# Retention's values centred through their weights, and four norms' column sums as two fp32r products

## The diff under test

Two parts. First, a matrix of ones in fp32r (`ones_r`) is made once. In the four norms that go through `opening`, ACT rounds `ssum` into `sum_hi` (in the place of `sq`), DVE subtracts to make `sum_lo` (in the place of `ssum`), and PE sums both by fp32r products with `ones_r` into one PSUM group. Second, PE turns the values with the plain transposes that it uses elsewhere; `centre` goes. In its place DVE takes the mean over the 128 outputs of each row from the raw value weights, in place in `w_raw`, two tiles for each pass, and POOL waits for that (`w_centred`) before it splits these tiles. POOL's loop over the weight tiles is cut in three for it, with the same order of tiles. Some semaphores are merged: the tap weights' load is counted on `vec_loaded`, the decay's on `diffs_loaded` (so ACT's exponential of it waits for all four small loads), and the swaps of retention on those of the attention.

```diff
+        ones_r = rm.take("ones_r", [P, P], F32R)
...
+        sum_lo, sum_hi = (Region(nc, (at, at + 4 * KB)).take(name, [P, T], F32R)
+                          for name, at in (("sum_lo", free0), ("sum_hi", free0 + 4 * KB)))
...
-        centre = rr.take("centre", [P, P])
+        w_mean = rr.take("w_mean", [P, 2 * RET_HEADS, KT])
...
# POOL
-            with n.loop(pool, (MLP_AT - W_TILES["conv_in"]) // 2 - 1, w_loaded0=16, w_loaded1=16, lin_done0=1,
+            with n.loop(pool, (RET_AT - W_TILES["conv_in"]) // 2 - 1, w_loaded0=16, w_loaded1=16, lin_done0=1,
                         lin_done1=1, w_rounded=2):
+                split_weights(0)
+                split_weights(1)
+            for pair in range(W_TILES["ret"] // 2):
+                for q in range(2):
+                    if pair % 3 == 1:
+                        pool.wait_ge(S["w_centred"], pair // 3 * 2 + q + 1)
+                    split_weights(q)
+            with n.loop(pool, (MLP_AT - RET_END) // 2, w_loaded0=16, w_loaded1=16, lin_done0=1, lin_done1=1,
+                        w_rounded=2):
                 split_weights(0)
                 split_weights(1)
...
# PE
+            def split_stats():
+                n.next("ssum_added", KT)
+                pe.wait_ge(S["sum_split"], n.next("sum_split"))
+                b = take_cd()
+                for i, part in enumerate((sum_hi, sum_lo)):
+                    op = column_sums(part, ones_r, b, i == 0, i == 1)
+                op.then_inc(S["stats_done"], 1)
...
-                norm_stats()
+                split_stats()
...
-            def centred_turn(v):
...
+            def value_turn(v):
+                turn(lambda c: chunk(v, c), BLOCKS)[1].then_inc(S["v_turned"], 1)
...
-                centred_turn(v_in[0])
+                value_turn(v_in[0])
...
-                centred_turn(v_in[1])
+                value_turn(v_in[1])
...
# ACT
+            def round_sum():
+                act.wait_ge(S["ssum_added"], n.now("ssum_added"))
+                act.copy(sum_hi[:, :], ssum[:, :]).then_inc(S["sum_hi"], 1)
...
-            act.dma_start(dw_sb[:, :, :], dw).then_inc(S["dw_loaded"], 16)
+            act.wait_ge(S["ones_loaded"], 16)
+            act.copy(ones_r[:, :], ones[:, :])
+            act.dma_start(dw_sb[:, :, :], dw).then_inc(S["vec_loaded"], 16)
...
+                round_sum()
                 norm_stats()
...
-            act.dma_start(lg[:, 0:2, :], decay).then_inc(S["decay_loaded"], 16)
+            act.dma_start(lg[:, 0:2, :], decay).then_inc(S["diffs_loaded"], 16)
...
-            act.wait_ge(S["decay_loaded"], 16)
+            act.wait_ge(S["diffs_loaded"], 4 * 16)
...
# DVE
+            def split_sum():
+                after("sum_hi")
+                dve.tensor_tensor(sum_lo[:, :], ssum[:, :], sum_hi[:, :].bitcast(F32),
+                                  ALU.subtract).then_inc(S["sum_split"], 1)
...
             def gated_side(name, h, side_sb):
+                split_sum()
                 clear_sum()
...
+            split_sum()
             for dst in (qT, kT):
                 step(dve.memset(dst[:, :], 0.0))
...
+            split_sum()
             step(dve.memset(raw[0][:, :, :], 0.0))
...
             def decay_args():
-                dve.scalar_tensor_tensor(centre[:, :], ones[:, :], -1.0 / P, ident[:, :], ALU.mult,
-                                         ALU.add).then_inc(S["centre_ready"], 1)
...
+            def centre_weights(i):
+                for q in range(2):
+                    mean = w_mean[:, 2 * i + q, :]
+                    dve.wait_ge(S[f"w_loaded{q}"], 16 * ((RET_AT + 6 * i) // 2 + 2))
+                    step(dve.tensor_reduce(mean, w_raw[q][:, :, :], AX.X, ALU.add))
+                    dve.scalar_tensor_tensor(w_raw[q][:, :, :], mean.unsqueeze(2).to_broadcast([P, KT, P]), -1.0 / P,
+                                             w_raw[q][:, :, :], ALU.mult, ALU.add).then_inc(S["w_centred"], 1)
+            centre_weights(0)
             for i in range(RET_HEADS // 2):
...
                     evacuate(rqT[:, :], 0)
+                    centre_weights(i + 1)
                 for h in range(2):
                     finish(h)
```

More of the change, by code:

```diff
@@ L1576, in conv_pass @@
                 gate(c - 1)
-            act.wait_ge(S["dw_loaded"], 16)
+            act.wait_ge(S["vec_loaded"], 2 * 16)
             round_weights(0)
@@ L2014, in _ @@
                 act.wait_ge(S[f"ab_free{b}"], n.now(f"ab_free{b}"))
-                swap_halves("rq_swapped", qs, rqT)
+                swap_halves("q_swapped", qs, rqT)
                 after_ab()
-                swap_halves("rk_swapped", r_m1[0], rkT)
+                swap_halves("k_swapped", r_m1[0], rkT)
                 pass_ab(2)
@@ L2345, in _ @@
                 step(dve.memset(ypad[u][:, 0:PAD], 0.0))
-            dve.wait_ge(S["dw_loaded"], 16)
+            dve.wait_ge(S["vec_loaded"], 2 * 16)
             next_cd()
@@ L2877, in decay_args @@
                     dve.tensor_copy(lg[high, 3, e::2], lg[high, 1, 1 - e::2])
-                after("diffs_loaded", 3 * 16)
+                after("diffs_loaded", 4 * 16)
                 apart, toward = steps[:, 0:P], steps[:, P:2 * P]
@@ L2902, in turned_pair @@
                     after(name, 4 * 16)
-                    if name == "rq_swapped":
+                    if name == "q_swapped":
                         after("rot_loaded", 32)
@@ L2951, in _ @@
                     decay_args()
-                turned_pair("rq_swapped", rqT, qs, "rq_ready")
+                turned_pair("q_swapped", rqT, qs, "rq_ready")
                 evacuate(mix[:, i * 2 + PAIRS, :], 0)
-                turned_pair("rk_swapped", rkT, r_m1[0], "rk_ready")
+                turned_pair("k_swapped", rkT, r_m1[0], "rk_ready")
                 evacuate(mix[:, i * 2 + 1 + PAIRS, :], 1)
```

## What the kernel has to compute

```python
def rms_norm(x, g):
    y = x32 * lax.rsqrt(jnp.mean(x32 * x32, axis=-1, keepdims=True) + EPS)
    return y * g

# retention, 4 heads, key width 64, value width 128, seq 1024
rv = r_v.reshape(bsz, seq, RET_HEADS, RET_V_DIM)
ret = bidirectional_retention(rq, rk, rv, ...)        # linear in rv
ret = head_group_norm(ret, gain)                      # (y - mean(y)) * rsqrt(var(y) + EPS), over the 128 of a head
x = x + concat(na_out, silu(r_g) * ret) @ w_out
```

## Baseline

| | |
|---|---|
| time of 3 runs, median (lowest to highest) | 2423.76 us (2423.67 to 2424.69) |
| span of the profiled execution, first to last instruction | 2422.7 us |
| its own time beside the span | not shown on the page; the runs' median is 1.06 us above the span |
| busy share of PE / DVE / ACT / POOL | 98% / 67% / 44% / 39% |
| mean granted TensorE clock | 0.997 of full |

### Its profile

One profiled execution on the slowest core, in us unless ns is written; L12 is line 12 of the kernel. 1 busy time (PEld: TensorE's weight loads), 2 busy tenths in 40 slices (PEclk: granted clock), 3 DMA queues, 4 the chain that ended last, 5 costly groups with the idle time before them and its releaser, 6 DMA issues.

```text
span 2422.7 us, 31585 instructions
## 1 busy us (share of the span) xinstructions
PE 2373.7 (98%) x11548; PEld 1870.4 (77%) x11548; DVE 1617.2 (67%) x2013; ACT 1066.1 (44%) x1630; POOL 942.1 (39%) x528
## 2 busy tenths in 40 slices
PE   9999999999999999999999999999999999999997
PEld 6888648887777777777787777788877888788885
DVE  6999874467647466475856555455688777638985
ACT  5556572235545545456432333223353444444334
POOL 2899912332222222222233111212345455465553
PEclk9999999999999999999999999999999999999999
DMA  3111142221111111111132111221126666876773
GB/s 137 44 43 52 65 182 109 78 87 60 45 40 41 41 40 44 41 40 41 40 100 70 44 41 33 81 78 36 52 113 158 149 159 156 231 293 233 274 250 122
DMA packets 112228, 238.76 MB, mean 99 GB/s; under 512 B 42472, under 2 KB 45416, under 8 KB 112104
## 3 DMA queue, kind: packets, MB, share of 16 engines
q1 hardware_dynamic: 73152, 216.28, 27.8%
q10 hardware_dynamic: 38952, 20.76, 3.9%
HBM read 184.44 MB, written 46.27 MB: 95 GB/s over the span
## 4 chain that ended last, share of the span: by engine, by line
PE 82%; DVE 7%; POOL 3%; ACT 3%; issue 3%; DMA 1%; ACTq 0%; SPq 0%; DVEq 0%; POOLq 0%
PE ps_A L873 24%; PE ps_B L873 23%; PE ps_B L1373 8%; PE ps_A L1373 7%; PE ps_C L1373 4%; PE ps_D L1373 2%; POOL ta L795 1%; PE ps_C L893 1%; PE ps_B L966 1%; PE ps_B L1119 1%; PE ps_C L1011 1%; POOL accp L795 1%; PE ps_D L1011 1%; PE ps_D L1104 1%; PE ps_D L1092 1%
## 5 line engine op out<-in xcount | busy, mean ns | idle before, releaser
L769 POOL CAST w_hi<-w_raw 128x1024 fp32r<-128x1024 f32 x98 | 107.9, 1101 | 1090.4 <-issue 475.9
L762 POOL TENSOR_TENSOR w_lo<-w_raw,w_hi 128x1024 fp32r<-128x1024 f32 x124 | 304.4, 2456 | 50.1 <-ACT w_hi L1513 42.2
L838 POOL TENSOR_TENSOR down_w_lo<-d_raw,down_w_hi 128x512 fp32r<-128x512 f32 x112 | 178.2, 1612 | 141.8 <-ACT down_w_hi L2210 141.8
L873 PE MATMUL ps_A<-HA_hi,w_hi 128*128 128x512 f32 x640 | 201.6, 396 | 4.7 <-POOL w_lo L762 2.2
L873 PE MATMUL ps_B<-HA_hi,w_hi 128*128 128x512 f32 x640 | 202.4, 397 | 2.5 <-POOL w_lo L762 1.5
L873 PE MATMUL ps_A<-HA_lo,w_hi 128*128 128x512 f32 x640 | 197.6, 390 | 0.0
L873 PE MATMUL ps_B<-HA_lo,w_hi 128*128 128x512 f32 x640 | 197.4, 390 | 0.0
L873 PE MATMUL ps_A<-HA_hi,w_lo 128*128 128x512 f32 x640 | 197.3, 390 | 0.0
L873 PE MATMUL ps_B<-HA_hi,w_lo 128*128 128x512 f32 x640 | 197.3, 389 | 0.0
L873 PEld LDWEIGHTS ps_A<-HA_hi,w_hi 128*128 128x128 f32 x640 | 117.1, 188 | 30.8 <-issue 5.0
L873 PEld LDWEIGHTS ps_A<-HA_lo,w_hi 128*128 128x128 f32 x640 | 120.1, 188 | 25.6
(11 more groups left out here) (489 smaller groups left out, 5926.6 us busy)
## 6 DMA issues: line engine op xcount, KB each, us to landing
w_raw<-w_dram SPq DMA_DIRECT2D x124, 512.0 KB, 3.3
d_raw<-w_dram SPq DMA_DIRECT2D x64, 512.0 KB, 4.5
t_raw<-u_dram SPq DMA_DIRECT2D x56, 512.0 KB, 5.7
a_raw<-w_dram SPq DMA_DIRECT2D x32, 512.0 KB, 7.7
u_dram<-b SPq DMA_DIRECT2D x56, 256.0 KB, 4.9
u_dram<-t SPq DMA_DIRECT2D x48, 256.0 KB, 7.0
X<-x_dram SPq DMA_DIRECT2D x16, 512.0 KB, 6.8
d_raw<-w_dram SPq DMA_DIRECT2D x32, 256.0 KB, 3.0
```

Of the source, the lines that this page charges most:

```text
L762: pool.tensor_tensor(w_lo[q][:, :, :], w_raw[q][:, :, :], w_hi[q][:, :, :].bitcast(F32), ALU.subtract).then_inc(S[f"w_ready{q}"], 1)
L769: pool.tensor_copy(w_hi[q][:, :, :], w_raw[q][:, :, :]).then_inc(S["w_rounded"], 1)
L838: pool.tensor_tensor(lo[:, :, :], d_raw[i % 3][:, down_parts(x), :], hi[:, :, :].bitcast(F32), ALU.subtract).then_inc(S["down_split"], 1)
L873: op = pe.matmul(AB[b][:, cols], wt[:, w0 + k, :], act[:, k, cols], start=(first and k == ks[0] and step == 0), stop=(last and k == ks[-1] ...
```

## A guess before measuring

PE, busy 98% of the span, bounds the kernel. Norms +1.4, first pair +3.1 and second pair -1.84 gave +2.7 us on the 2422.7 span, 2425.4, plus 1.06: 2426.4 us, range 2422.3 to 2431.0.

## Measured

About level: a run takes 0.25% more time than it did.

After the change the kernel took 2430.50 us, median of 7 runs (2427.51 to 2434.67), against 2423.76 us before (7 runs, 2421.92 to 2424.78): a ratio of 1.0025, 95% interval 1.0016 to 1.0035. That is slower, by 6.7 us. The profiled execution after took 2427.92 us with a span of 2426.1 us, 3.4 us over the span before; it is one of the quicker of the seven. Both distances need explaining: the 3.4 us that a trace shows, and the 3.3 us more of the median.

What follows compares the result with a forecast made beforehand.

Steps and rivals of the forecast that it cites:

- the part that I had left to the clock and to late keys: Outcomes nearly all past 2428.6 us, from PE clock falls in new gaps or late first-pair keys; chance 0.32.
- my own signs of being wrong: A reduction far from 1.2 us, low clock behind a new gap, or decay tables ending less than 2.7 us later.
- Norms: Four column sums: norms 1 and 3 together -1.38, norm 2 +1.3, norm 4 +1.45; in all +1.4 us.
- that case: Norms 2 and 4 if DVE's subtraction beats POOL's cast: PE waits 1.60 us, less 0.69 saved, +0.91.
- First value tile: First retention pair: centring delays POOL's split, so PE waits 3.6 us, or 4.9 if DVE's second subtraction gets the port.
- The step that failed: Retention's decay load, waiting with three others on one semaphore, lies inside the delay already counted; cost nothing.
- Keys: First pair: decay tables end 4 us later, keys ready at 1563.8, key turn 4.0 us later; pair +3.1 (1.2 to 5.2).
- by the same: First pair: the rotation's start and end move by the decay tables' delay, 4 us (bounds 2.7 and 6).
- The clock: Rival: PE's clock falls in new gaps, mostly hidden behind the value tile, elsewhere 1.7 us each; 0.32 with late keys.
- Second pair: Second retention pair: centring hidden before PE needs the third value tile, so both turns save, -1.84 us.
- The median above the span: Whole kernel: the median stands 1.06 us above the profiled span, and the same is added after the change.
- only the PE work counts: Rival: splits and centrings early everywhere, PE saves 6.4 us, 2417.3; decided at the first value tile; chance 0.04.

Runs made afterwards that it cites:

- Own semaphore: The change with the decay transfer counted on vec_loaded, so Exp no longer waits for the three step transfers: 2427.88 us, ratio 1.0017 to the kernel before.
- early place: The change with the first two value tiles centred between the seventh and eighth output copies, not behind the eighth: 2429.53 us, 1.0022 to the kernel before.
- the filled wait: The change with 20 throwaway products on PE ahead of the first value tile: 2427.13 us, 1.0013 to the kernel before.
- the key wait filled: Both repairs (earlier centring, separate decay semaphore), only norms 1 and 3 split, plus eight throwaway products before the first key turn: 2419.93 us, 0.9985 to the kernel before.
- early + own: The change with centring before the last output copy and the decay transfer on a separate semaphore, all four norms split: 2422.23 us, 0.9997 to the kernel before.
- the one with norms 1 and 3: The change with earlier centring and a separate decay semaphore, norms 2 and 4 back to one float32 product: 2420.36 us, 0.9987 to the kernel before.
- the one with no norms: The change with earlier centring and a separate decay semaphore, all four norms back to one float32 product: 2421.13 us, 0.9989 to the kernel before.

## Looking back

### Why the prediction was right and wrong

The forecast was 2426.4 us, a loss of 2.7; measured were 6.7 by the medians and 3.4 by the profiled spans. The sign and the places were right; the size was short, and one part that I had costed at nothing was a cause. The time lies in the range, but above the forecast's own bounds (2424 to 2428.6), in the part that I had left to the clock and to late keys. That it lies inside is in part luck: the range wasn't drawn for the semaphore, and one of my own signs of being wrong, a low clock behind a new gap, did come. The 3.4 us in turn are flattered by the 1.5 us of the MLP's clock: up to the second pair the trace is 4.63 us late.

*Norms.* Forecast +1.4, in the trace +1.14. Norms 1 and 3 were hidden: -0.86 (0.08 of it ahead of the sums) and -0.78 (-0.69 each forecast). At norm 4 DVE went first, +0.90 against the 0.91 of that case; POOL's cast paid, 2.10 us for 1.04, as at norm 2. Norm 2 cost +0.90 at once, +0.16 at the key sums and +0.82 in small steps up to norm 3, +1.88 in all (1.3 forecast, bounds 0.7 to 2.4). The last two belong to it: between norms 2 and 3 the seven kernels with norm 2 split fell back 0.9 to 1.1 us against the kernel before, the five without 0.0 to 0.2. That it goes by DVE's queue, as forecast for the key sums, is argued, not shown.

*First value tile.* Wait 4.59 us (3.6 to 4.9 forecast, the upper case: DVE's second centring went first and POOL's subtraction paid). Reductions 1.22 us (1.23 forecast).

*The step that failed.* "The decay table's load now waits with three others on one semaphore, inside the delay counted above", and with it "Nothing here is on the chain, and I cost it at nothing". In the profiled execution it was indeed almost inside: Exp's result came at 1539.8, DVE was free for it at 1539.6. But it was a floor of its own. It held with the centring out of the way (4.85 us of wait), and without any centring (4.10 us in the execution profiled, whose time is that of the upper 5 of 12 runs). Own semaphore and early place together took 8.3 us off the change; either alone 2.6 or 1.0. In the change's own trace its share is small: with the own semaphore and the late place the first pair still costs 5.10 us of 5.33. What took that pair from 3.1 to 5.33 there is in the next two paragraphs.

*Keys.* Forecast 4.0 us late, in the trace 7.39 - 1.14 = 6.25. The tables' end was as forecast: 1548.57, less the 1.14 of the norms 3.4 us late (4 forecast). What I missed lies behind it: I let the rotation move "by the same", but moved it met POOL's split of the next tile, and one multiplication took 3.30 us. (My bounds for this pair don't follow either: 2.7 and 6 less 0.92 are 1.8 and 5.1, not 1.2 and 5.2.) A chain that is late falls upon transfers and splits that it used to miss.

*The clock.* I said that a fall behind the value tile "is mostly hidden, as PE then waits for keys anyway". The fall came, cost 2.16 us at its place, and 1.2 of them counted. So the first pair came to +5.33 (+4.75 wait, +2.16 clock, -0.66 up to the key turn, -0.92 second turn) instead of +3.1, just over its upper bound of 5.2. The rule of the Trainium skill that I cited there (TensorE: Matmul & The Clock Gate, "What's actually happening"), that an idle PE is throttled until it has been busy again, fits this gap; behind the 1.43 us waits of norms 2 and 4 the clock stayed at 1.00.

*Second pair.* -1.84 forecast, -1.84 in the trace (+6.47 to +4.63), with no wait.

*The median above the span.* I added the 1.06 us of before, but that isn't time around the span: it holds the distance of that execution from its median. The runs after lie further apart (7.2 us against 2.9), and their mean clock goes with their time: 0.998 for the quickest, 0.995 for the slowest; 0.003 of 2430 us is 7.3 us. So most of it is how often or how long the clock was low, as far as three digits tell. That the shared semaphore is the reason, by waits of varying length, isn't shown: with the own semaphore the range was 3.6 us, but 7.0 with the early place too, and 3.8 with the filled wait, which keeps the shared one. One part is seen, the 1.5 us behind the MLP's gap. Which waits the slowest run had isn't known, as only one execution was profiled.

*Of the rivals,* "only the PE work counts" was right about what stood in its way and about the place: the idle 5.41 us before the last copy do hold the centring. With the semaphore mended it gave 2422.23, not 2417.3, since the first turn goes into the wait for the keys and norms 2 and 4 stay exposed.

The best of the versions keeps the split sums at norms 1 and 3, centres before the last copy and gives the decay transfer its semaphore: 2420.36 us, or 2419.93 with the key wait filled. Both are faster than the kernel before.

### What to carry to other kernels

When a change merges semaphores to save one, cost it as an edit of its own: the waiter then stands behind the last of the transfers, and a floor that lies just under another delay shows only once that delay is gone. Where an instruction is put in a queue decides more than what it costs: with the semaphore mended, the same 4.9 us of centring cost the first pair 5.1 us in one place (+3.61 to +8.71 in the trace), and none some 6 us earlier. And when undoing the supposed cause changes little, look in the new trace for the second chain before giving the theory up.

### What was not expected of the hardware

The same idle time of PE did not always lead to the same clock. Before the key turn three kernels waited 2.24 us. In early + own the granted clock stayed at 1.00; in the one with norms 1 and 3 it fell to 0.62; in the one with no norms to 0.66 over the 5 us behind it. At the kernel's start an execution of the own semaphore's kernel waited 2.36 us until 9.80 and lost 2.8 us behind it (0.31 us ahead of the kernel before at that place, 2.49 late at 18.12); two other kernels waited 2.14 and 2.32 us there and lost nothing. The windows of the former and of the one with 2.14 us:

```profile
8.00:13.00 5.00, 2.66 (x8) 0.82 1.03 412
13.00:18.00 5.00, 5.00 (x13) 0.50 1.03 399
```

```profile
13.00:18.00 5.00, 5.00 (x24) 1.00 1.04 400
```

A change that saves less than these 2 us per gap can be read from the traces' places better than from the medians.
